# One ScalarE root function, a two-pass correction and half-height turns in a two-block network kernel

**Profiler page.** One profiled execution on the slowest core, in us unless ns is written; L12 is line 12 of the kernel. 1 busy time (PEld: TensorE's weight loads), 2 busy tenths in 40 slices (PEclk: granted clock), 3 DMA queues, 4 the chain that ended last, 5 costly groups with the idle time before them and its releaser, 6 DMA issues.

```text
span 3132.8 us, 30263 instructions
## 1 busy us (share of the span) xinstructions
PE 3001.3 (96%) x12160; PEld 1610.9 (51%) x12160; DVE 1631.9 (52%) x2702; ACT 945.9 (30%) x1780; POOL 245.8 (8%) x174
## 2 busy tenths in 40 slices
PE   7999999999999999999999999999999998899997
PEld 2456556766664444444444446775745643433332
DVE  6466777566662555545454434333376626433334
ACT  4101463388782200000000003222255503222223
POOL 1000232000000000000000000000000000334332
PEclk9999999999999999999999999999999999899999
DMA  6113212000003311111021111100210023699994
GB/s 252 54 54 118 84 76 95 32 1 1 1 27 136 94 51 43 40 41 54 28 91 46 37 70 41 34 28 29 78 41 28 1 81 122 227 357 348 361 324 181
DMA packets 61512, 298.19 MB, mean 95 GB/s; under 512 B 14826, under 2 KB 21242, under 8 KB 39868
## 3 DMA queue, kind: packets, MB, share of 16 engines
q1 hardware_dynamic: 45244, 271.05, 23.8%
q0 software_dynamic: 16128, 25.21, 2.2%
HBM read 365.32 MB, written 31.55 MB: 127 GB/s over the span
## 4 chain that ended last, share of the span: by engine, by line
PE 84%; DVE 9%; ACT 5%; DMA 1%; issue 1%; POOL 0%; another core or an unknown queue 0%; SPq 0%; DVEq 0%; POOLq 0%; ACTq 0%
PE ps L1398 16%; PE ps L1525 8%; PE ps L3102 7%; PE ps L906 5%; PE ps L1750 5%; PE ps L1322 4%; PE ps L3124 3%; PE ps L1721 3%; PE ps L2557 3%; PE ps L1061 3%; PE ps L763 3%; DVE arena L1206 2%; PE ps L909 2%; ACT arena L1160 2%; PE ps L2314 2%; PE ps L1865 2%
## 5 line engine op out<-in xcount | busy, mean ns | idle before, releaser
L1398 PE MATMUL ps<-arena 128*128 128x512 f32 x1232 | 529.6, 592 | 1.0 <-DVE arena L1429 1.0
L1398 PEld LDWEIGHTS ps<-arena 128*128 128x128 f32 x1232 | 233.3, 189 | 297.3 <-issue 287.4
L1525 PE MATMUL ps<-arena 128*128 128x512 f32 x616 | 264.5, 592 | 0.0
L3102 PE MATMUL ps<-arena 128*64 128x512 f32 x1024 | 228.6, 598 | 7.4 <-DMA arena<-in_wgu_dram,arena 7.4
L1206 DVE TENSOR_SCALAR_CACHE_REDUCE arena<-ps 128x1280 f32<-128x1280 f32 x96 | 139.3, 1489 | 111.9 <-PE ps L1061 111.9
L1525 PEld LDWEIGHTS ps<-arena 128*128 128x128 f32 x616 | 116.6, 189 | 147.8 <-issue 143.7
L906 PE MATMUL ps<-arena 128*128 128x512 f32 (+1 forms) x432 | 174.1, 557 | 0.7 <-DVE arena L389 0.7
L1750 PE MATMUL ps<-arena 128*128 128x512 f32 x392 | 170.9, 592 | 0.0
L2217 POOL COPY arena<-arena 64x512 f32<-64x512 f32 x8 | 5.6, 696 | 1801.2 <-DVE arena L2210 1800.9
L3102 PEld LDWEIGHTS ps<-arena 128*64 128x64 f32 x1024 | 74.1, 137 | 139.4 <-issue 139.4
L1061 PE MATMUL ps<-arena 64*128 64x512 f32 (+1 forms) x576 | 125.2, 552 | 20.7 <-ACT arena L1142 11.6
(11 more groups left out here) (454 smaller groups left out, 4511.9 us busy)
## 6 DMA issues: line engine op xcount, KB each, us to landing
arena<-in_wgu_dram SPq DMA_DIRECT2D x32, 2048.0 KB, 8.1
arena<-in_wed_dram SPq DMA_DIRECT2D x32, 1024.0 KB
arena<-in_wmod_dram SPq DMA_DIRECT2D x24, 1024.0 KB, 4.9
arena<-in_wup_dram SPq DMA_DIRECT2D x22, 1024.0 KB, 4.8
arena<-in_wout_dram SPq DMA_DIRECT2D x16, 1024.0 KB, 4.8
yslot<-arena SPq DMA_DIRECT2D x32, 512.0 KB, 9.4
arena<-in_wdn_dram SPq DMA_DIRECT2D x16, 704.0 KB, 4.0
arena<-in_w2b_dram SPq DMA_DIRECT2D x9, 1024.0 KB, 4.9
```

The lines of the kernel that those rows point to most:

```text
L1398: ins = mm(bk(b), left[:, k], right[:, k], k == 0, k == 3)
L1525: ins = mm(bk(b), sb(left + k * 128, 128), right(k), k == 0, k == 10)
L3102: ins = mm(bk(b, 512, *rows), sb(XB + i % 2 * 1024 + k * 128 + 64 * side, 64), sb(w + k * 512, 512), k == 0, k == 7)
```

**Old kernel.**

| what | value |
|---|---|
| time, median of 3 runs | 3131.47 us (3129.05 to 3137.8) |
| the profiled execution's own time | 3134.05 us |
| its span | 3132.8 us |
| TensorE matmul busy | 3001.3 us, 96% |
| VectorE busy | 1631.9 us, 52% |
| ScalarE busy | 945.9 us, 30% |
| ScalarE table loads of L960 and of L962 | 27 of 1283 ns each |
| ScalarE table loads of L306 and of L308 | 21 of 1283 ns each |
| correction passes L977, L979, L981, 128x512 | 692, 772, 1038 ns |
| TensorE waits for VectorE: L909 on L988, L273 on L301, L929 on L977 | 4.1, 6.6, 2.6 us in all |
| TensorE waits for ScalarE: L327 on L605, L1061 on L1181, L2754 on L2610 | 6.7, 7.4, 3.3 us in all |
| TensorE waits for DMA in the experts: L3102, L3088 | 7.4, 5.9 us in all |

**Reference program.**

```python
def rms_norm(x, g):
    xf = x.astype(jnp.float32)
    y = xf * lax.rsqrt(jnp.mean(xf * xf, axis=-1, keepdims=True) + EPS)
    return (y * g.astype(jnp.float32)).astype(x.dtype)
...
    qa = apply_rope(rms_norm(qa.reshape(b, n, A_HEADS, HEAD_DIM), qn_a), cos, sin)
...
    def block_ffn(args):
        xb, e = args
        return (jax.nn.silu(xb @ w_gate[e]) * (xb @ w_up[e])) @ w_down[e]
```

**Modification.** The root is one function, Abs_reciprocal_sqrt, in `act_rsqrt` and in the projections. In the projections ScalarE also squares the root into a buffer of its own (two, in turn), and VectorE's correction is y ((x + eps) y^2 - 3) in two passes; the factor -0.5 is multiplied into the gains once. In the experts a block is turned in sixteen pieces of 64 rows in place of eight of 128, each half into its own PSUM bank, and the weights of the next matmul are read from the new places.

```diff
     def act_rsqrt(y, x, ready, done):
         A.wait_ge(*(yield ready))
-        st.activation(y, x, ACT.Ln).then_inc(*A.step())
-        adone()
-        st.activation(y, y, ACT.Exp, scale=-0.5).then_inc(*A.step(done))
+        st.activation(y, x, ACT.Abs_reciprocal_sqrt).then_inc(*A.step(done))
...
+    YY = [SC + 2048, SC + 4096]
+    GHALF = M_S + 130
+    gains = ("qna", "kna", "qnd", "knd")
...
-                st.activation(y, bk(bank[("qss", i - 1)], size), ACT.Ln, bias=con("eps")).then_inc(*A.step())
+                st.activation(y, bk(bank[("qss", i - 1)], size), ACT.Abs_reciprocal_sqrt, bias=con("eps")).then_inc(*A.step())
                 adone()
-                st.activation(y, y, ACT.Exp, scale=-0.5).then_inc(*A.step(("qe", i - 1)))
+                st.activation(sb(YY[t % 2], size), y, ACT.Square).then_inc(*A.step(("qe", i - 1)))
...
+        vt.tensor_scalar(sb(GHALF, 4), sb(M_P + PO["qna"][0], 4), -0.5, None, MUL).then_inc(*V.step())
...
-                w, y = sb(SC + 2048, size), sb(LN0 + t % 2 * 512, size)
+                w, y = sb(YY[t % 2], size), sb(LN0 + t % 2 * 512, size)
                 V.wait_ge(*(yield ("qe", i - 1)))
+                vt.scalar_tensor_tensor(w, bk(bank[("qss", i - 1)], size), EPS, w, ADD, MUL).then_inc(*V.step(("qx", i - 1)))
                 vdone()
-                vt.scalar_tensor_tensor(w, bk(bank[("qss", i - 1)], size), EPS, y, ADD, MUL).then_inc(*V.step(("qx", i - 1)))
-                vdone()
-                vt.scalar_tensor_tensor(w, w, -0.5, y, MUL, MUL).then_inc(*V.step())
-                vdone()
-                vt.scalar_tensor_tensor(y, w, 1.5, y, ADD, MUL).then_inc(*V.step())
+                vt.scalar_tensor_tensor(y, w, -3.0, y, ADD, MUL).then_inc(*V.step())
...
     def pe_ex(i):
-        for h2 in range(2):
-            yield from claim(h2)
-            P.wait_ge(*(yield ("xg", i)))
-            for k in range(4):
-                ins = turn(bk(h2, 128, off=k * 128), sb(XG + i % 2 * 1024 + (4 * h2 + k) * 128, 128), ident)
-            ins.then_inc(*P.step(("ex", i, h2)))
-            held[h2] = [("xb", i, h2)]
+        yield from claim(0, 1)
+        P.wait_ge(*(yield ("xg", i)))
+        for k in range(8):
+            for side in range(2):
+                rows = 64 * side, 64 * side + 64
+                ins = turn(bk(side, 64, off=k * 64), sb(XG + i % 2 * 1024 + k * 128, 128, *rows), con("ident", *rows)[:, 64 * side:64 * side + 64])
+                if k == 7:
+                    ins.then_inc(*P.step(("ex", i, side)))
+        for side in range(2):
+            held[side] = [("xb", i, side)]
...
-                ins = mm(bk(b, 512, *rows), sb(XB + i % 2 * 1024 + k * 128 + 64 * side, 64), sb(w + k * 512, 512), k == 0, k == 7)
+                ins = mm(bk(b, 512, *rows), sb(XB + i % 2 * 1024 + side * 512 + k * 64, 64), sb(w + k * 512, 512), k == 0, k == 7)
```

More of the change, by code:

```diff
@@ L987, in dve_qkv @@
                         V.wait_ge(*(yield ("qk", roped[u - 2])))
-                    vt.scalar_tensor_tensor(N, bk(bank[("proj", i - 1)], size), par(g, 0), y, MUL, MUL).then_inc(*V.step(("qn", i - 1)))
+                    vt.scalar_tensor_tensor(N, bk(bank[("proj", i - 1)], size), sb(GHALF + gains.index(g), 1), y, MUL, MUL).then_inc(*V.step(("qn", i - 1)))
                     vdone()
@@ L993, in dve_qkv @@
                 else:
-                    vt.scalar_tensor_tensor(sb(dst, size), bk(bank[("proj", i - 1)], size), par(g, 0), y, MUL, MUL).then_inc(*V.step(("qn", i - 1)))
+                    vt.scalar_tensor_tensor(sb(dst, size), bk(bank[("proj", i - 1)], size), sb(GHALF + gains.index(g), 1), y, MUL, MUL).then_inc(*V.step(("qn", i - 1)))
             if i - 5 in mod_at:
```

**Estimate beforehand.** TensorE was taken to set the pace over most of the span, with the DMA engines also at 98% in the experts. The terms -7 - 4.5 - 2 - 1.5 - 1 = -16 gave 3115 us, range 3103 to 3127.

**After the run.** Change in run time: -1.1%.

| | before | after |
|---|---|---|
| median | 3132.59 us (3129.05 to 3137.8, 4 runs) | 3101.23 us (3098.61 to 3103.42, 4 runs) |
| the profiled execution's own time, its span | 3134.05, 3132.8 us | 3098.61, 3097.3 us |

The ratio is 0.9886, 95% interval 0.9869 to 0.9903: faster by about 1%, 31 us by the medians and 35.5 us between the two spans. 3115 us had been forecast, with a range from 3103.

The account below looks back on a forecast made before the run.

Parts of the forecast that it names:

- The projections, -7: Projections: waits on the norm's VectorE passes and the modulation sums behind them should mostly go, about -7 us.
- 10.4 us are to be had there, whatever the others save: Projections, 300 to 520 us: TensorE is busy 209.56 of 220 us, so only its idle time can be won.
- The front, -4.5: Front: the second function and its table load, 1.28 + 0.63 us, fall away three times; about -4.5 us.
- The experts, 0 give or take 5: Experts: TensorE and DMA both 98% busy; sixteen half turns in eight pairs cost what eight whole ones do.
- routing (-2): Ahead of routing: the faster root shortens a wait of 3.3 us on ScalarE, -2 us.
- attention (-1.5): Attention: two table loads are swapped for two, but its root comes sooner, -1.5 us.
- the end (-1): The tail: mostly VectorE's work, so only -1 us.
- The way to the other side: Experts: half turns do not overlap, 0.9 us more per block, 28 us over 32, about 3143 us; slower: 0.07.

**Why the prediction was wrong.**

The direction was right and the size was about half: 16 us forecast, 31 us measured by the medians. Between the two traces it is 35.5 us, by stages 7.9 (front), 12.0 (projections), 2.5 (attention), 2.0 (MLP to latent attention), 3.6 (output and routing), 5.5 (experts), 2.0 (end). The traces show more than the medians, since the execution traced before lies 1.5 us above its median and the one after 2.6 below; the 2.0 of the end and part of the front's 7.9 are such chance. Tried one at a time on the kernel before, the one-function root outside the projections gave 11.3 us where 9 had been forecast, the root and the two passes in the projections 12.5 where 7 had, and the half-row turns 9.7 where nothing had.

The main cause of what was measured: TensorE paces the kernel. In the projections its waits for roots, correction passes and late sums fell from 14.6 to 7.4 us, and the same 1064 matmuls took 293.5 in place of 298.4 us, because most of the stretches at half clock went with the waits: when the waits were filled with extra matmuls, and nothing was taken from the other engines, those 1064 took 290 to 292 us and the clock stayed full. In the experts TensorE's own work got shorter, a block's turns from 0.93 to 0.64 us. Outside the projections the roots shortened waits.

- **The projections, -7. The step that failed: "10.4 us are to be had there, whatever the others save".** It took TensorE's idle time as the most that could be won. The waits did fall by 7.1 us in the whole stage; but the stage got 12.0 us shorter. Two things were off. The stretch read, 300 to 520 us, is part of a stage that runs from 266.9 to 579.8 and has 14.6 us of idle time. And idle time is not the bound: in the stretches behind the long waits (2.65, 3.58 and 4.72 us) the granted clock stood at 0.5 to 0.7 for some microseconds, so that 32 matmuls took 9.36 us right after the wait of 4.72, and 32 of the same shape 7.15 later. The clock was in the rows that the prediction used (0.98 in the projections, 0.93 in the front) and was not read. The Trainium skill (TensorE: Matmul & The Clock Gate, "HAM oscillation") tells of a kernel whose waits let the clock fall, so that the next work starts cold and pays half its throttled time; this trace agrees, with 4.8 us of busy time given back here.
- **The front, -4.5.** That its waits on the roots shrink was right: they fell by 3.2 us. The size was not: the front got 7.9 us shorter, with 4.7 of busy time at a clock of 0.98 in place of 0.93. With the one-function root alone outside the projections it got 6.3 us shorter, 3.9 of waits. The busy time is not all the change's. Most of the stretch at a low clock before lay at 80 to 92 us, behind 32 matmuls of two columns and no long wait, and with the front unedited its busy time was anything from 80.2 to 83.3 us. No run filled the front's waits.
- **What the saved table loads and the dropped pass are worth.** The change took 69 us of loads from ScalarE in the projections, and that most of it is worth nothing was right. Both halves count: with the root alone changed the stage was 6.0 us shorter, with root and passes 10.6. Before, Ln and Exp each had a load of 1283 ns in front of every use, 27 and 27; after, none of the 27 jobs has one. The Trainium skill (ScalarE: Activation LUTs, "Table sets") has both functions in one set and one load for the two; this kernel's trace shows two, and the measurement decides.
- **The experts, 0 give or take 5. This term failed by most: the turns alone gave 9.7 us (0.9969, 0.9959 to 0.9979).** Two premises were wrong. DMA engines that were 98% busy were taken as a bound: with the turns alone changed they moved 365 in place of 358 GB/s over blocks without a wait, and the experts took 379.3 in place of 386.8 us. And sixteen half turns were taken to cost what eight whole ones do, 0.11 us a pair, as read from 64-row loads in attention, whose matmuls stream 512 columns. Their weight loads took 0.58 us, 0.07 a pair, where eight whole ones took 0.86, and a block's turns 0.64 in place of 0.93 us. The two halves of a pair start 3 to 4 ns apart. The Trainium skill (TensorE: Matmul & The Clock Gate, "Packing small matmuls") has loads and matmuls of different row groups overlap; that agrees with the sixteen loads of about 140 ns each that fit in 0.58 us. Each half also streams 64 columns in place of 128, and no run separates the two. A block's period fell from 11.71 to 11.48 us, some 7 us over the blocks; the rest of the 9.7 fits the end, 1.6 us shorter in every later trace, and waits for weights of about 5 us in mid-stage that came in three of five traces with whole turns and in neither with half ones; their cause stays open.
- **The rest, -4.5 for routing (-2), attention (-1.5) and the end (-1).** It was 8.1 (3.6 with the output, 2.5, 2.0), and 2.0 in the stages between, which had no term. Of attention's 2.5, 1.5 lie in its first twelve scores, 3.95 us before and 2.42 after, still under the last dip of the projections; with the root outside the projections alone it was 0.9. The end got about as much sooner, 1.6 to 2.4 us, in the runs that left its roots as they were, so its gain is not shown to be the root's.
- **The way to the other side**, half turns that do not overlap and cost 0.9 us more a block, did not come about: a block's turns took 0.29 us less.

The three parts measured alone multiply to 0.9893, the whole change is 0.9886 (0.9869 to 0.9903). So the size is accounted for within the noise, and no interplay of the parts is needed.

**What to carry to other kernels.**

Where TensorE paces a kernel, price its waits from two columns: the idle time, and what matmuls of one shape take right behind the wait against a later place; in the projections the second was two thirds as much again (4.8 on 7.1 us). Compare several executions before a dip of the clock is put down to a change: those of the projections came back wherever the stage was unedited, the front's second one changed its length. Follow a stage to the first matmul of the next one before its idle time is summed. An engine or queue at 98% is not yet a wall: look at whether anything waits for it in the stretch, since here its rate still rose by 2%.

**What the runs showed that was not expected.**

- Turning a block's rows in halves is cheaper than whole even though it is twice the instructions: 16 loads and matmuls in 0.72 us against 8 in 1.10.
- GpSimd's gather of a block's rows, 2569 ns each before, takes 1035 ns with the new turns (32 each). It starts earlier, 1.03 us behind a block's first turn in place of 1.37, and so is through before most of a VectorE copy of 128x4096, beside which it ran before. It is off the path, and its cause was not tried.
- An extra f32 matmul of 256 columns cost 0.43 us at full clock (two records of 0.22), 27.6 us for 61 of them.
